# A hybrid decoder layer with a streamed mixture of experts on one core: tokens gathered by single-pass matmuls on split operands, hidden rows turned by transposes, and some expert matrices loaded in two halves

## The chip, the cores and the metric

The kernel runs on one core of a Trainium2 chip. The metric is the device time of one execution in microseconds; the lower the better. "Median" is the median over runs of the same kernel.

## What is computed

One decoder layer for 256 prompt tokens and 8 sample tokens of width 2048: a modulated norm, one input projection, two recurrent mixers, an output projection, and then a mixture of experts with 4 groups of 8 experts, top 1 group and top 2 experts in it. The change lies in the mixture of experts:

```
def hier_moe(h, w_router_group, w_router_expert, w_exp_gate, w_exp_up, w_exp_down):
    hf = h.reshape(B * T, D)
    p_group = softmax(hf @ w_router_group); g_sel = argmax(p_group)
    logits_e = (hf @ w_router_expert) of the chosen group
    top_v, top_i = lax.top_k(logits_e, 2)
    w_top = softmax(top_v) * p_sel
    comb = einsum('nk,nke->ne', w_top, one_hot(top_i, 8))
    for grp in range(4):
        wgt = comb * (g_sel == grp)[:, None]
        hg = einsum('nd,edf->enf', hf, w_exp_gate[grp])      # D = 2048, F = 512
        hu = einsum('nd,edf->enf', hf, w_exp_up[grp])
        hid = silu(hg) * hu * wgt.T[:, :, None]
        out = out + einsum('enf,efd->nd', hid, w_exp_down[grp])
```

All weights are fp32; each of the 32 experts has three matrices of 4 MB.

## The kernel before, in words

The order of work is written out by hand, one instruction list per engine, with semaphores between them. The first half of the time goes to the projections and the mixers. The experts come after that, two at a time, in 16 pairs (`moe_pair`).

**Slots and loads.** Three slots of 4 MB in SBUF form a ring. A pair has six steps, one matrix each: step 0 gate of the first expert, 1 its up matrix, 2 gate of the second expert, 3 down of the first, 4 up of the second, 5 down of the second. Matrix s lies in slot s % 3. All loads are issued by SyncE (`expert_load`, L503) in this order. A load waits on `m_step`, which TensorE raises at the end of each step: the load of a step waits until the step three places before it has been worked through. The first load waits on the output projection's twelfth tile, the second and third on its last tile, since the projection's weights lie there until then.

**Gather.** Each expert takes up to 64 tokens. VectorE makes a matrix `disp` of zeros and ones (`moe_dispatch`, L1832), and TensorE gathers the tokens for both experts of a pair as a matmul of the token rows `h_tok` by `disp` (`moe_gather`, L2691), in four groups of four k. ScalarE (`moe_gather_out`, L1163) and VectorE (L1838) take turns to write the result to `xg`, the stationary operand of the gate and up matmuls (`moe_in`, L2712). The gather for the next pair runs between steps 4 and 5; that for pair 0 runs before and inside step 0, in `moe_pair` with `first=True`. These gathers are fp32 matmuls, which the profile shows as two instructions each.

**Token rows.** `h_tok` is filled with transposed, not yet normalised tokens during the output projection; ScalarE then scales them by the reciprocal norm in two instructions (`tokens_out`, L1138) that lie around the two exponentials of the routing (L1142, L1144). Gather 0 waits for both (`h_norm`) and for the first `disp` (`m_dp`).

**Routing.** VectorE works through a chain of small dependent instructions (L1771 to L1825) that choose group and experts, with the two exponentials on ScalarE in between, and then makes the first `disp`.

**Turn and down.** The hidden rows of an expert (`sg2`) are turned by `moe_turn` (L2734): eight matmuls of 64 by 64 with an identity; ScalarE writes the result to `hid_t` (L1176). `moe_down` (L2725) multiplies by the down matrix, 16 matmuls of 512 columns. ScalarE and VectorE split its result into two parts, `y_hi` and `y_lo`, each in a type that TensorE multiplies in one pass ("fp32r"), and during the next pair `moe_scatter` (L2701, L2702) adds these to the tokens. For the last pair `last_scatter` does it, followed by the final norm and the stores.

GpSimd has little to do around the experts; its last piece of work before them is the sum of squares at L704 and L712.

Of the kernel before, what the change touches and what calls it, by code (L numbers as in the profile page):

```python
# [16 lines left out]
F32 = mybir.dt.float32  # L17
# [46 lines left out]
def hymba_layer(nc, x_prompt, x_sample, state_gla, state_rwkv, state_shift, c_prompt, c_sample,  # L64
# [6 lines left out]
    with ctx:  # L71
# [35 lines left out]
        sizes = (("ring", (MOE_SLOTS - 1) * RING + KD * NT), ("ht", KD * NT), ("g2", 1024), ("pj", NTILE * NT))  # L107
        with ExitStack() as parts:
            ring_r, ht_r, g2_r, pj_r = (parts.enter_context(nc.sbuf_tensor(f"{name}_parts", [P, cols], F32R))
                                  for name, cols in sizes)  # L110
        ring, ht_flat, g2, pj_flat = (sb(name, cols) for name, cols in sizes)
# [11 lines left out]
        ct = sb("ct", KD * CPAD)[:].rearrange("p (k n) -> p k n", n=CPAD)  # L123
        lm = sb("lm", 8 * P)[:].rearrange("p (l n) -> p l n", n=P)
# [8 lines left out]
        ada_row = sb("ada_row", BANK)  # L133
# [106 lines left out]
        most_f, most = room(1), room(1).bitcast(I32)  # L240
        h_tok = room(TC * D).rearrange("p (c k r) -> p c k r", c=TC, r=P)
        xg = room(KD * P).rearrange("p (k s) -> p k s", s=P)
# [4 lines left out]
        hid_t = room(FF).rearrange("p (e c s) -> p e c s", e=2, s=SLOT)  # L247
        disp = room(TC * P).rearrange("p (c s) -> p c s", c=TC)
# [142 lines left out]
        def _(sp):  # L391
# [100 lines left out]
            def expert_load(pair, step, freed=None):  # L492

                if freed is not None:
                    sp.wait_ge(S("m_step"), freed)
                elif step == 0:
                    sp.wait_ge(S("out_ps"), 12)
                else:
                    sp.wait_ge(S("out_ps"), KD)
# [3 lines left out]
                sp.dma_start(wide_slot(step).rearrange("p (k f) -> p k f", f=src.shape[2]), src)\  # L503
                    .then_inc(S(f"m_full{step % 3}"), 16)
# [3 lines left out]
            for step in range(3, STEPS):  # L508
                expert_load(0, step, step - 2)
# [24 lines left out]
        def _(pool):  # L534
# [163 lines left out]
            for k in range(KD):  # L698
# [7 lines left out]
                if k < KD - 1:  # L706
# [3 lines left out]
                    else:  # L710
                        pool.wait_ge(S("sq_acc"), k)
                        pool.tensor_tensor(sq_acc, sq_acc, sq_mid[k % 2], ALU.add).then_inc(S("sq_acc"), 1)  # L712
            pool.wait_ge(S("state_out"), 48)
# [6 lines left out]
        def _(act):  # L720
# [447 lines left out]
            def moe_pair(t, ga):  # L1168
# [72 lines left out]
        def _(dve):  # L1241
# [586 lines left out]
            def moe_dispatch(n, t):  # L1828

                for q in range(2):  # L1830
                    for c in range(TC):
                        last = dve.tensor_scalar(disp[:, c, q * SLOT:(q + 1) * SLOT], slot_no[:, 0, :],  # L1832
# [128 lines left out]
        def _(pe):  # L1961
# [745 lines left out]
            def moe_in(step, e, bank, k0, k1):  # L2707
# [7 lines left out]
                if k1 == KD:  # L2715
                    last.then_inc(S("m_step"), 1)

            def moe_down(step, e):

                w = wide_slot(step).rearrange("p (k f) -> p k f", f=D)  # L2720
                for n in range(2):
                    for c in range(4):
# [4 lines left out]
                    last.then_inc(S("m_step" if n else "m_yb"), 1)  # L2727

            def moe_turn(e):

                for c in range(4):
                    for h in range(2):
# [204 lines left out]
```

## Time and profile before

| | us |
|---|---|
| median of 3 runs | 1876.94 (1876.34 to 1884.71) |
| profiled execution, its own time | 1875.18 |
| its span, first to last instruction | 1873.5 |
| TensorE busy | 1771.7 (95%) |
| VectorE busy | 714.0 (38%) |
| ScalarE busy | 471.0 (25%) |
| GpSimd busy | 212.7 (11%) |

The load queue of SyncE moves 608.45 of the 629.71 MB. On the page, the slices of the span from the 20th to the 39th show 428 to 435 GB/s; these are the experts. A busy TensorE isn't necessarily what bounds such a stretch, since its rows also count time in which an instruction is in the pipeline.

### The profile page before, as it was taken

Reading aid. Unit: us, or ns where it says so; the run is one execution under the profiler, and the core shown is the slowest. Engines: PE = TensorE matmul, PEld = TensorE weight load, DVE = VectorE, ACT = ScalarE, POOL = GpSimd, SP = SyncE. Lnnn points to the kernel's source line nnn. Section 1 sums busy time; section 2 is a strip of 40 time slices with the busy share of each in tenths; the row PEclk is TensorE's granted clock in tenths of the full one; section 3 lists DMA queues with packets and bytes.
Section 4 is the critical chain, followed back from the end, with each engine's and each line's share of the span. In section 5 each row is a group of like instructions: output and inputs, shape, how many; then the busy total and the mean of one; then the engine's idle time right before and its main releaser. Section 6 shows DMA issues by size and latency. Waiting matters only on the chain.

```text
span 1873.5 us, 37855 instructions
## 1 busy us (share of the span) xinstructions
PE 1771.7 (95%) x16527; PEld 1267.9 (68%) x16527; DVE 714.0 (38%) x1523; ACT 471.0 (25%) x842; POOL 212.7 (11%) x295
## 2 busy tenths in 40 slices
PE   5689999999988989999899999999999999999997
PEld 2168779988856666899666656666566665666656
DVE  1145564455673554643222333222322223222234
ACT  3044333444621211344211111111111111111114
POOL 1000000021038780333000000000000000000000
PEclk8889999999999999899999999999999999999997
DMA  9989884674388779342699999999999999999992
GB/s 365 419 304 335 299 309 135 202 254 152 135 310 349 297 301 372 109 146 91 281 431 428 434 431 432 432 430 434 429 434 430 432 432 430 435 428 434 431 432 78
DMA packets 111124, 629.71 MB, mean 336 GB/s; under 512 B 8932, under 2 KB 76956, under 8 KB 81823
## 3 DMA queue, kind: packets, MB, share of 16 engines
q1 hardware_dynamic: 105150, 608.45, 80.1%
q0 software_dynamic: 5120, 17.44, 2.8%
q10 hardware_dynamic: 754, 2.33, 0.4%
q8 instruction: 82, 1.34, 0.3%
q14 instruction: 18, 0.15, 0.0%
HBM read 618.65 MB, written 9.56 MB: 335 GB/s over the span
## 4 chain that ended last, share of the span: by engine, by line
PE 43%; DMA 13%; DVE 1%; issue 0%; ACT 0%; POOL 0%; POOLq 0%; DVEq 0%; ACTq 0%
PE pb L2712 18%; DMA ring<-in_w_exp_up 13%; PE pb L2691 7%; PE pb L2725 6%; PE pb L2701 2%; PE pb L2702 2%; PE pb L2069 2%; PE pb L2070 2%; PE pb L2071 1%; PE pb L2734 1%; PE pb L2607 0%; PE pb L2744 0%; PE pb L2741 0%; PE pb L2614 0%; PE pb L2742 0%
## 5 line engine op out<-in xcount | busy, mean ns | idle before, releaser
L2712 PE MATMUL pb<-ring,pj 128*64 128x256 f32 x4096 | 466.0, 381 | 5.8 <-DMA ring<-in_w_exp_up 5.8
L2712 PEld LDWEIGHTS pb<-ring,pj 128*64 128x64 f32 x4096 | 285.9, 137 | 170.6 <-DMA ring<-in_w_exp_up 19.9
L2069 PE MATMUL pb<-ht_parts,ring_parts 128*128 128x264 f32 x1056 | 309.2, 293 | 7.1 <-DVE ring_parts L1324 6.2
L2070 PE MATMUL pb<-ring_parts 128*128 128x264 f32 x1056 | 301.9, 286 | 0.0
L2071 PE MATMUL pb<-ring_parts 128*128 128x264 f32 x1056 | 301.4, 285 | 0.0
L2725 PE MATMUL pb<-ring,pj 128*64 128x512 f32 x1024 | 226.0, 594 | 0.0
L2069 PEld LDWEIGHTS pb<-ht_parts,ring_parts 128*128 128x128 f32 x1056 | 201.6, 191 | 24.1 <-issue 16.0
L1864 DVE TENSOR_TENSOR pj_parts<-pb,pj_parts 64x512 fp32r<-64x512 f32 x128 | 88.2, 689 | 311.3 <-ACT pj_parts L1186 309.3
L2070 PEld LDWEIGHTS pb<-ring_parts 128*128 128x128 f32 x1056 | 201.8, 191 | 0.0
L2071 PEld LDWEIGHTS pb<-ring_parts 128*128 128x128 f32 x1056 | 200.7, 190 | 0.0
L1324 DVE TENSOR_TENSOR ring_parts<-ring,ring_parts 128x2048 fp32r<-128x2048 f32 x50 | 114.6, 2291 | 173.6 <-ACT ring_parts L790 173.5
L2725 PEld LDWEIGHTS pb<-ring,pj 128*64 128x64 f32 x1024 | 72.2, 137 | 132.0 <-issue 127.8
L2691 PE MATMUL pb<-pj 128*128 128x128 f32 x1088 | 132.5, 280 | 2.9 <-issue 1.7
L790 ACT CAST ring_parts<-ring 128x2048 fp32r<-128x2048 f32 x50 | 95.0, 1901 | 157.9 <-PE pb L2071 157.9
L2691 PEld LDWEIGHTS pb<-pj 128*128 128x128 f32 x1088 | 125.7, 193 | 11.2 <-issue 10.1
L1989 PE MATMUL pb<-ring,ct 128*32 128x512 f32 x768 | 102.0, 654 | 30.6 <-DMA ring<-in_w_ada 27.6
L1186 ACT CAST pj_parts<-pb 64x512 fp32r<-64x512 f32 x128 | 74.2, 580 | 191.0 <-PE pb L2725 189.4
L717 POOL TENSOR_TENSOR pj<-pj,ht 128x512 f32<-128x512 f32 x3 | 3.7, 1271 | 972.5 <-ACT pj L1237 972.5
L1848 DVE SCALAR_TENSOR_TENSOR xt<-pb,mod,xt 128x256 f32<-128x256 f32 x240 | 112.1, 476 | 0.0
L1847 DVE TENSOR_TENSOR misc<-misc,pb 128x8 f32<-128x8 f32 x240 | 36.8, 153 | 123.3 <-PE pb L2702 123.3
L1163 ACT ACTIVATE pj<-pb,rstd 128x112 f32<-128x112 f32 x136 | 37.0, 357 | 168.8 <-PE pb L2691 168.8
L1989 PEld LDWEIGHTS pb<-ring,ct 128*32 128x32 f32 x768 | 21.6, 115 | 77.4 <-issue 41.1
(470 smaller groups left out, 1962.4 us busy)
## 6 DMA issues: line engine op xcount, KB each, us to landing
ring<-in_w_exp_gate SPq DMA_DIRECT2D x32, 4096.0 KB, 17.7
ring<-in_w_exp_up SPq DMA_DIRECT2D x32, 4096.0 KB, 15.5
ring<-in_w_exp_down SPq DMA_DIRECT2D x32, 4096.0 KB, 17.1
ring<-in_w_ada SPq DMA_DIRECT2D x32, 2048.0 KB, 15.2
ring<-in_w_in SPq DMA_DIRECT2D x24, 2048.0 KB, 9.3
pj<-in_w_ada SPq DMA_DIRECT2D x32, 1024.0 KB, 7.8
ring<-in_w_ada_final SPq DMA_DIRECT2D x16, 2048.0 KB, 13.0
ring<-in_w_out SPq DMA_DIRECT2D x8, 2048.0 KB, 8.5
```

The source lines that it names most:

```text
L790: act.copy(w_hi[:, t % 2], weight_tile(ring, in_slot(t), t % 2)).then_inc(S("w_hi"), 1)
L1186: act.copy(y_hi[SLOT * e:SLOT * e + SLOT, (2 * n + h) * BANK:(2 * n + h + 1) * BANK], pb[2 + 2 * e + n][SLOT * h:SLOT * h + SLOT, :]).then ...
L1324: dve.tensor_tensor(weight_tile(ring_r, s, m), weight_tile(ring, s, m), w_hi[:, m].bitcast(F32), ALU.subtract)\
L1848: dve.scalar_tensor_tensor(out=xt[:, k, 0:NP_], in0=out[:, 0:NP_], scalar=mod[:, M_GT2, k, 0:1], in1=xt[:, k, 0:NP_], op0=ALU.mult, op1=AL ...
L1864: dve.tensor_tensor(y_lo[own_rows, cols], pb[2 + 2 * e + b // 2][SLOT * (b % 2):SLOT * (b % 2) + SLOT, :], y_hi[own_rows, cols].bitcast(F3 ...
L1989: last = pe.matmul(pb[7][g * CPAD:(g + 1) * CPAD, :], ct[:, k, :], w[:, j, g * BANK:(g + 1) * BANK], start=(k == 0), stop=(k == KD - 1))
L2069: pe.matmul(out, hi[:, k, :], ht_lo[:, k, :], start=(k == 0), stop=False)
L2070: pe.matmul(out, lo[:, k, :], ht_hi[:, k, :], start=False, stop=False)
L2071: last = pe.matmul(out, hi[:, k, :], ht_hi[:, k, :], start=False, stop=(k == KD - 1))
L2691: last = pe.matmul(pb[bank][:, j * P:(j + 1) * P], h_tok[:, c, 4 * b + j, :], disp[:, c, :], start=(c == 0), stop=(c == TC - 1))
L2712: last = pe.matmul(pb[bank][SLOT * h:SLOT * h + SLOT, e * 256:(e + 1) * 256], xg[:, k, SLOT * e:SLOT * e + SLOT], w[:, k, h * 256:(h + 1) ...
L2725: last = pe.matmul(pb[2 + 2 * e + n][SLOT * h:SLOT * h + SLOT, :], hid_t[:, e, c, :], w[:, c, at:at + BANK], start=(c == 0), stop=(c == 3))
```

## The change

Four edits, all in the experts.

1. **Gather in single passes.** `h_tok` is split into a high part in the one-pass type (written by ScalarE into memory free at that time, `H_HI`) and a low part (`h_lo`, in place). ScalarE writes the high part in five pieces (`H_ORDER`: k 0 to 7 of both token halves, then the rest); GpSimd scales the piece in place and subtracts the high part from it. `disp` is written in the one-pass type. Each gather matmul becomes two, low and high. Gather 0 waits for two pieces, gather 2 for all five.
2. **Turn by transposes.** Four transposes with the whole identity instead of eight 64 by 64 matmuls; ScalarE's copy becomes two.
3. **Pair 0 in halves.** The loads of steps 3 and 4 are issued in two parts of 2 MB: the first part as soon as TensorE has done 8 of 16 k of the matrix in that slot (`m_half`), the second as before. In pair 0 TensorE waits for each part by itself.
4. **Step 5 in halves.** For every pair, the down matrix of the second expert is loaded in two parts, both issued where the one load was; `moe_down` then takes the first two of its four chunks for all columns, and after that the other two.

```diff
+        H_HI = [[(range(0, 8), lm_r[:]), (range(8, 12), ct_r[:]), (range(12, KD), ada_r[:])],
+                [(range(0, 8), ht_r[:, D + P:D + P + 1024]), (range(8, KD), ht_r[:, D + P + 1024:2 * D + P])]]
+        H_ORDER = [(0, 0), (1, 0), (0, 1), (0, 2), (1, 1)]
...
-            def expert_load(pair, step, freed=None):
+            def expert_load(pair, step, freed=None, early=None):
-                if freed is not None:
+                if early is not None:
+                    sp.wait_ge(S("m_half"), early)
+                elif freed is not None:
                     sp.wait_ge(S("m_step"), freed)
...
-                sp.dma_start(wide_slot(step).rearrange("p (k f) -> p k f", f=src.shape[2]), src)\
-                    .then_inc(S(f"m_full{step % 3}"), 16)
+                dst = wide_slot(step).rearrange("p (k f) -> p k f", f=src.shape[2])
+                half = src.shape[1] // 2
+                if early is not None:
+                    sp.dma_start(dst[:, 0:half], src[:, 0:half]).then_inc(S(f"m_early{step}"), 16)
+                    sp.wait_ge(S("m_step"), freed)
+                    sp.dma_start(dst[:, half:], src[:, half:]).then_inc(S(f"m_full{step % 3}"), 16)
+                elif step == STEPS - 1:
+                    sp.dma_start(dst[:, 0:half], src[:, 0:half]).then_inc(S("m_part"), 16)
+                    sp.dma_start(dst[:, half:], src[:, half:]).then_inc(S(f"m_full{step % 3}"), 16)
+                else:
+                    sp.dma_start(dst, src).then_inc(S(f"m_full{step % 3}"), 16)
...
             for step in range(3, STEPS):
-                expert_load(0, step, step - 2)
+                expert_load(0, step, step - 2, step - 2 if step < STEPS - 1 else None)
...
+            pool.wait_ge(*once("rs_mid"))
+            pool.wait_ge(S("h2t_evac"), KD)
+            for i, (c, part) in enumerate(H_ORDER):
+                ks, mem = H_HI[c][part]
+                at = slice(ks[0], ks[-1] + 1)
+                pool.wait_ge(S("h_norm"), i + 1)
+                pool.tensor_scalar(h_tok[:, c, at, :], h_tok[:, c, at, :], ms_tok[:, c:c + 1], None, ALU.mult).then_inc(S("h_scaled"), 1)
+                pool.wait_ge(S("h_scaled"), i + 1)
+                pool.tensor_tensor(h_lo[:, c, at, :], h_tok[:, c, at, :], mem.bitcast(F32).rearrange("p (k r) -> p k r", r=P),
+                                   ALU.subtract).then_inc(S("h_low_out"), 1)
...
-            def tokens_out(c):
-                act.wait_ge(*once("rs_mid"))
-                act.wait_ge(S("h2t_evac"), KD)
-                act.activation(h_tok[:, c], h_tok[:, c], ACT.Identity, scale=ms_tok[:, c:c + 1]).then_inc(S("h_norm"), 1)
-            tokens_out(0)
+            def tokens_out(c, part):
+                ks, mem = H_HI[c][part]
+                act.activation(mem.rearrange("p (k r) -> p k r", r=P), h_tok[:, c, ks[0]:ks[-1] + 1, :], ACT.Identity,
+                               scale=ms_tok[:, c:c + 1]).then_inc(S("h_norm"), 1)
+            act.wait_ge(*once("rs_mid"))
+            act.wait_ge(S("h2t_evac"), KD)
+            for c, part in H_ORDER[0:2]:
+                tokens_out(c, part)
             act.wait_ge(*once("rt_d1"))
             act.activation(g_exp, g_exp, ACT.Exp).then_inc(once("rt_e1")[0], 1)
+            for c, part in H_ORDER[2:4]:
+                tokens_out(c, part)
             act.wait_ge(*once("rt_d2"))
             act.activation(e2, e2, ACT.Exp).then_inc(once("rt_e2")[0], 1)
-            tokens_out(1)
+            tokens_out(*H_ORDER[4])
...
                 for j in range(4):
+                    k = 4 * b + j
                     for c in range(TC):
-                        last = pe.matmul(pb[bank][:, j * P:(j + 1) * P], h_tok[:, c, 4 * b + j, :], disp[:, c, :],
-                                         start=(c == 0), stop=(c == TC - 1))
+                        pe.matmul(pb[bank][:, j * P:(j + 1) * P], h_lo[:, c, k, :], disp_r[:, c, :], start=(c == 0), stop=False)
+                        last = pe.matmul(pb[bank][:, j * P:(j + 1) * P], h_hi(c, k), disp_r[:, c, :], start=False, stop=(c == TC - 1))
...
             def moe_turn(e):
                 for c in range(4):
-                    for h in range(2):
-                        r = slice(SLOT * h, SLOT * h + SLOT)
-                        last = pe.matmul(pb[6][r, e * 256 + c * SLOT:e * 256 + (c + 1) * SLOT], sg_in_rows[r, e, c, :],
-                                         ident[r, r], start=True, stop=True)
+                    last = pe.transpose(pb[6][0:SLOT, c * P:(c + 1) * P], sg_in_rows[:, e, c, :], ident[:])
...
                 def hidden_out(e):
-                    act.copy(hid_t[:, e], pb[6][:, e * 256:(e + 1) * 256].rearrange("p (c s) -> p c s", s=SLOT))\
-                        .then_inc(S("m_ht"), 1)
+                    turned = pb[6][0:SLOT, :].rearrange("p (c h s) -> p h c s", h=2, s=SLOT)
+                    act.copy(hid_t[0:SLOT, e], turned[:, 0])
+                    act.copy(hid_t[SLOT:P, e], turned[:, 1]).then_inc(S("m_ht"), 1)
...
+                pe.wait_ge(S("m_part"), (t + 1) * 16)
+                pe.wait_ge(S("m_ht"), t * 2 + 2)
+                moe_down(5, 1, (0, 1))
                 moe_full(t, 5)
-                pe.wait_ge(S("m_ht"), t * 2 + 2)
-                moe_down(5, 1)
+                moe_down(5, 1, (2, 3))
...
             def moe_pe(ps):
                 pe.wait_ge(S("m_dp"), ps * 17 + 1)
                 if isinstance(ps, int):
-                    pe.wait_ge(S("h_norm"), TC)
+                    pe.wait_ge(S("h_low_out"), 2)
```

## Rows read from the trace of the kernel before

**Rows 1.** Windows: stretch, length, engines' busy us, TensorE clock, DMA share, GB/s.
```profile
912.00:922.00 10.00, 10.00 (x86) 7.36 (x85) 1.25 (x2) 1.09 (x4) 0.00 (x0) 1.00 0.08 31
922.00:932.00 10.00, 10.00 (x89) 6.58 (x87) 1.37 (x8) 2.31 (x4) 0.00 (x0) 1.00 0.69 266
990.00:1049.00 59.00, 58.69 (x466) 37.35 (x464) 17.47 (x56) 8.71 (x21) 0.00 (x0) 1.00 1.00 430
```

**Rows 2.** Timeline of SyncE's issues in pairs 0 and 1: start, length.
```profile
924.42 0.33 SPq L503 DMA_DIRECT2D ring<-in_w_exp_down  x1
940.84 0.33 SPq L503 DMA_DIRECT2D ring<-in_w_exp_down  x1
```

**Rows 3.** The chain that ended last, in order of time: start, length.
```profile
932.70 15.71 DMA ring<-in_w_exp_up
...
991.43 15.24 DMA ring<-in_w_exp_up
...
1807.29 15.29 DMA ring<-in_w_exp_up
...
1822.62 7.13 PE pb L2712 x64
1829.75 3.77 PE pb L2691 x32
1833.52 1.09 PE pb L2734 x16
```

**Rows 4.** Timeline of TensorE in pair 0: start, length, instructions merged.
```profile
905.83 3.53 PE L2691 MATMUL pb<-pj 128*128 128x128 f32 x16 [1.66 <-issue]
...
916.44 1.95 PE L2712 MATMUL pb<-ring,pj 128*64 128x256 f32 x16
...
929.91 0.44 PE L2744 MATMUL pb<-ident,pj 128*128 128x128 f32 x2
...
936.04 1.16 PE L2734 MATMUL pb<-ident,pj 64*64 64x64 f32 x16
...
948.45 7.13 PE L2712 MATMUL pb<-ring,pj 128*64 128x256 f32 x64 [0.78 <-DMA ring<-in_w_exp_up]
```

**Rows 5.** Timeline of VectorE in the routing.
```profile
896.60 0.17 DVE L1779 TENSOR_TENSOR pj<-pj 128x12 f32<-128x12 f32 x1
...
900.52 0.16 DVE L1795 TENSOR_TENSOR pj<-pj 128x3 f32<-128x3 f32 x1
...
904.98 0.74 DVE L1832 TENSOR_SCALAR pj<-misc,pj 128x64 f32<-128x64 f32 x4
```

**Rows 6.** Timeline of ScalarE: the first token scaling.
```profile
895.93 2.00 ACT L1138 ACTIVATE pj<-pj,misc 128x2048 f32<-128x2048 f32 x1
```

**Rows 7.** Timeline of GpSimd (POOL) and of VectorE at 658 us.
```profile
658.55 1.26 POOL L659 TENSOR_TENSOR ring<-ring 128x512 f32<-128x512 f32 x1
...
658.71 1.66 DVE L1645 TENSOR_TENSOR ring<-ring,lm 128x512 f32<-128x512 f32 x1
...
666.80 0.68 DVE L1645 TENSOR_TENSOR ring<-ring,lm 128x512 f32<-128x512 f32 x1
```

**Rows 8.** Groups of GpSimd instructions: busy us, mean ns, idle before.
```profile
L683 POOL TENSOR_TENSOR ring_parts<-ring,ring_parts 128x2048 fp32r<-128x2048 f32 x2 | 9.0, 4538 | 0.0
...
L709 POOL COPY pj<-pj 128x264 f32<-128x264 f32 x1 | 2.2, 2204 | 1.2 <-ACT pj L1105 1.2
...
L592 POOL COPY g<-ident 16x1024 f32<-16x1024 f32 x1 | 1.0, 1032 | 0.1
```

**Rows 9.** Weight loads of one line: ns min/median/max, first and last start, forms.
```profile
L2071 PEld LDWEIGHTS pb<-ring_parts x1056: 187/188/330, 106.7 to 891.5; 128*128 128x128 f32 x176
...
L2071 PEld LDWEIGHTS pb<-ring_parts,g_parts x16: 93/94/95, 119.9 to 125.3; 128*16 128x16 f32 x16
```

**Rows 10.** Windows, as in the first group: 2 MB loads early in the kernel.
```profile
50.00:60.00 10.00, 7.85 (x54) 4.22 (x47) 1.83 (x5) 0.90 (x2) 0.00 (x0) 1.00 1.01 419
```

More of the change, by code:

```diff
@@ L1831, in moe_dispatch @@
                     for c in range(TC):
-                        last = dve.tensor_scalar(disp[:, c, q * SLOT:(q + 1) * SLOT], slot_no[:, 0, :],
+                        last = dve.tensor_scalar(disp_r[:, c, q * SLOT:(q + 1) * SLOT], slot_no[:, 0, :],
                                                  slots[:, c, bass.ds(t * 2 + q, 1)], None, ALU.is_equal)
@@ L2705, in moe_full, with moe_in @@
                 pe.wait_ge(S(f"m_full{step % 3}"), (t * 2 + step // 3 + 1) * 16)
-            def moe_in(step, e, bank, k0, k1):
+            def moe_in(step, e, bank, k0, k1, early=False):
                 w = wide_slot(step).rearrange("p (k f) -> p k f", f=FF)
@@ L2716, in moe_in, with moe_down @@
                     last.then_inc(S("m_step"), 1)
-            def moe_down(step, e):
+                elif early:
+                    last.then_inc(S("m_half"), 1)
+            def moe_down(step, e, cs):
                 w = wide_slot(step).rearrange("p (k f) -> p k f", f=D)
                 for n in range(2):
-                    for c in range(4):
+                    for c in cs:
                         for h in range(2):
@@ L2740, in moe_places @@
                 for c in range(TC):
-                    pe.matmul(pb[6][:, 0:2], disp[:, c, :], comb[:, c, bass.ds(i * 2, 2)], start=(c == 0), stop=False)
+                    pe.matmul(pb[6][:, 0:2], disp_r[:, c, :].bitcast(F32), comb[:, c, bass.ds(i * 2, 2)], start=(c == 0), stop=False)
                 pe.matmul(pb[6][:, 0:2], own_slot, comb[0:NS, TC, bass.ds(i * 2, 2)], start=False, stop=True)
                 for c in range(TC):
-                    last = pe.transpose(pb[7][:, c * P:(c + 1) * P], disp[:, c, :], ident[:])
+                    last = pe.transpose(pb[7][:, c * P:(c + 1) * P], disp_r[:, c, :].bitcast(F32), ident[:])
                 last.then_inc(S("m_wt"), 1)
@@ L2774, in moe_pair @@
                 moe_full(t, 1)
-                moe_in(1, 0, 1, 0, 6)
-                if not first:
+                if first:
+                    moe_in(1, 0, 1, 0, 8, early=True)
+                    moe_in(1, 0, 1, 8, 11)
+                else:
+                    moe_in(1, 0, 1, 0, 6)
                     moe_scatter(t, range(8, 12))
-                moe_in(1, 0, 1, 6, 11)
-                if not first:
+                    moe_in(1, 0, 1, 6, 11)
                     moe_scatter(t, range(12, KD))
@@ L2790, in moe_pair @@
                 moe_in(2, 1, 0, 8, KD)
-                moe_full(t, 3)
+                if first:
+                    pe.wait_ge(S("m_early3"), 16)
+                else:
+                    moe_full(t, 3)
                 pe.wait_ge(S("m_ht"), t * 2 + 1)
@@ L2797, in moe_pair @@
                     pe.wait_ge(S("m_add"), (t - 1) * KD + KD)
-                moe_down(3, 0)
-                moe_full(t, 4)
-                moe_in(4, 1, 1, 0, KD)
+                if first:
+                    moe_down(3, 0, (0, 1))
+                    moe_full(t, 3)
+                    moe_down(3, 0, (2, 3))
+                    pe.wait_ge(S("m_early4"), 16)
+                    moe_in(4, 1, 1, 0, 8)
+                    moe_full(t, 4)
+                    moe_in(4, 1, 1, 8, KD)
+                else:
+                    moe_down(3, 0, range(4))
+                    moe_full(t, 4)
+                    moe_in(4, 1, 1, 0, KD)
                 pe.wait_ge(S("m_wte"), t + 1)
```

24 lines of the change are left out of this document (16 added, 8 removed).

## The prediction, made before the result was known

> **What bounds the kernel.** I read the page's slices first: from the 20th on, the load queue and TensorE both look full, so the question there is which of the two waits for the other. The windows answer it [rows 1]: a whole pair from 990 to 1049 us moves 430 GB/s at a DMA share of 1.00, and TensorE is idle for 0.31 us of 59. The chain of waits shows the same pattern once per pair [rows 3]: the load of the second expert's up matrix is issued, TensorE catches up and waits for it. Issues at 991.43 and 1807.29 are 14 pairs apart, so a pair takes 58.28 us, and one 4 MB matrix takes 58.28 / 6 = 9.71 us of the queue. So from the fourth load of pair 0 to the last load, time is bytes over a full queue; a faster TensorE wins nothing there. What can move the end is (a) when the queue becomes full for good, in pair 0, (b) what TensorE does after the last up matrix has landed, (c) the rate of the queue itself.
>
> For (a), windows and issue times [rows 1, 2]: from 912 to 922 us the queue moves 31 GB/s, since three matrices fill three slots and the fourth load is issued only at 924.42, when TensorE is through with matrix 0. From 922 to 932 it moves 266 GB/s, that is 2.66 MB, or 6.2 us at 431 GB/s: bytes run from about 925.8, 1.4 us after the issue. This lead of 1.4 us is what a load needs so that the queue doesn't run dry.
>
> For (b): the last up matrix lands at 1807.29 + 15.29 = 1822.58. From there the chain runs through TensorE alone [rows 3]: 7.13 us of the up matrix, four gathers of 1.89 and a turn of 1.09, then the last down matrix at about 1838.4. No load shows up in it any more.
>
> **Part 1, halves in pair 0.** The first half of matrix 3 now goes out when TensorE has done 8 of 16 k of matrix 0, at 916.44 + 1.87 = 918.3 instead of 924.42 [rows 2, 4]. Bytes would run 919.7 to 924.6; the second half (issued near 924.4) 925.8 to 930.7; matrix 4's halves (issued near 927.8 and at 932.7 [rows 3]) follow without a gap to 940.4. Matrix 5 still needs the slot of matrix 2, issued at 940.84 less what TensorE gained by then (d): bytes from 942.25 - d. Before, they began at 925.8 + 2 x 9.71 = 945.25. So the idle queue is worth 3.0 + d, not the 4.9 us of half a slot, because matrix 5 becomes the late one. The same happens once more: matrix 4 of pair 1 was issued at 991.43, after TensorE waited 0.78 in pair 0 [rows 3, 4]; now at 991.43 - 0.78 - 2d = 989.3, while the queue wants it at 942.25 - d + 5 x 9.71 - 1.4 = 988.75. That gives back 0.6. Bounds of this part: 0 to -4.9; taken -3.0 - d + 0.6.
>
> **Part 2, the gather.** Before, a gather is 16 instructions; 32 take 3.77 us on the chain, so 118 ns each [rows 3] (the very first 16 took 3.53 us [rows 4]). After, it is again 16: eight (k, token half) pairs times low and high part. Each loads 128 columns of weights. For this one-pass type the load takes 188 ns for 128 columns and 94 for 16 [rows 9], (188 - 94) / 112 = 0.84 ns a column, so 107 ns for 128: the weight load alone sets a spacing of 107 ns, whatever the pass costs. So a gather goes from 1.89 to between 1.71 and 1.89 us; I take 0.05 saved each, 0.2 per pair. No row shows this type with 128 moving columns; the rivals below hold both ends.
>
> **Part 3, the turn.** It was 16 instructions, 1.09 us on the chain [rows 3] (1.16 with its tail [rows 4]); two transposes take 0.44 with the last one's way through the array [rows 4], so four take at most 0.88, and 0.47 at a gather instruction's 118 ns: 0.2 to 0.6 saved, taken 0.45. The evacuation is two ScalarE copies instead of one; the down matmuls come 3.6 us later, so it stays hidden. With the gathers d = 0.65 at matrix 2, and the tail (b) is 0.65 shorter.
>
> **Part 4, the last down matrix in two parts.** TensorE never waits for it in the rows, so it wins nothing. It adds 16 loads, the halves of pair 0 two more. Bound of the cost: 2 MB loads of 8 KB runs moved 419 GB/s over a full queue [rows 10] against 430 [rows 1], 0.13 us for 2 MB; at 18 to 20 smaller loads 0 to 2.5 us. The runs here are 16 KB, so I take 0.8.
>
> **Part 5, high and low parts of the tokens, and who pays.** ScalarE's work is as before: 4,096 elements, only cut into five pieces (2.00 us for 2,048 [rows 6]). New are ten GpSimd instructions, for each piece a scaling and a subtraction. Prices [rows 8]: 1.03 us for a copy of 1,024 elements, 4.54 us for a subtraction of 2,048 into the one-pass type, so 2.3 for 1,024 and 1.2 for 512. Sum: 3 x (1.03 + 2.3) + 2 x (0.6 + 1.2) = 13.6 us, plus 0.8 for the gaps. They start when ScalarE has the first piece, at 895.93 + 1.1 = 897.05. Alone they would be ready in time: the two pieces that gather 0 waits for at about 904.1, against the gather at 905.83; the rest by 911.5, against gather 2 at 914.5.
>
> But they run beside the routing on VectorE [rows 5], a dependent chain from 896.60 to 905.72 whose last step, the dispatch, is what gather 0 has waited for (904.98 + 0.74). About 20 of its instructions read two SBUF operands. How such an instruction stands beside GpSimd is shown at 658 us [rows 7]: the VectorE instruction takes 0.68 alone; started 0.16 us behind a GpSimd one it took 1.66 and ended at 660.37, 0.56 after GpSimd's end at 659.81. It stood still until GpSimd was through. One-input GpSimd work takes part too: a copy of 264 elements took 2.20 us where 1,024 can take 1.03 [rows 8]. So a VectorE instruction gets in between two GpSimd ones, finishes in 0.1 us, and its successor meets the next. I followed the chain with one such instruction per gap: the exponent that ScalarE waits for (900.52 [rows 5]) comes at about 909.3, after eight GpSimd instructions; the last piece then waits for ScalarE behind it, and its two GpSimd instructions (3.4 us) fall on the rest of the chain; dispatch ends near 917. Delay of gather 0: 11 us. Bounds: 0 (no such lock for small operands), 7 (only subtractions hold, two VectorE instructions per gap), 13.6 (every GpSimd instruction in full). I take 11, the reading nearest to those rows.
> The Trainium skill, page "SBUF — State Buffer", section "Who interferes with whom", calls this an exclusive lock for the whole instruction against any GpSimd instruction that reads SBUF. By that rule the scalings count as well, and the delay is 11; by the rows at 658 us alone [rows 7], which show two-input work, 7 to 8. The trace agrees as far as it goes: 1.66 against 0.68 us.
>
> **Sum.** Everything in pair 0 follows gather 0, and the queue was idle only until 925.8, so a delay D costs D - 3.0 - d at matrix 5. With D = 11: +11 - 3.0 - 0.65 + 0.6 (pair 1) - 0.65 (tail) + 0.8 (split) = +8.1 us. The profiled execution was 1875.18 us (span 1873.5), 1.8 under the median of 1876.94; +8.1 on these gives 1883.3 for such an execution and 1885 for the median.
>
> **Rivals.**
> *The routing isn't held (chance 0.20).* D = 0 to 0.7: the sum is -3.65 + 0.6 - 0.65 + 0.8 = -2.9, so 1874. For it: routing operands are 12 to 96 elements, and only 512-element ones are shown held [rows 7]. Against: a held instruction waits however short it is. It decides when D is under about 3.
> *The one-pass gather is really cheaper (0.10).* If weight loads hide better than 107 ns and a matmul costs half of the 118 ns, a gather saves 0.94, so four of them 3.7, 3.5 more than assumed, once by matrix 5 and once in the tail, and pair 1 gives nothing back. With D = 11 that is +8.1 - 3.5 - 3.5 - 0.6 = +0.5, 1877; with D = 0 it is -2.9 - 7.6 = -10.5, 1866. The weight loads [rows 9] speak against it.
> The Trainium skill, "TensorE: Matmul & The Clock Gate", section "Back-to-back issue gap", gives about 81 ns for 128 columns. By it 16 matmuls would be 1.30 us, an estimate from that page, and the time about 1880 with D = 11; the measured 118 ns [rows 3] disagree, though for another type.
> *The other side: the short one-pass matmul costs more than the one it replaces (0.05).* Its place is the four gathers of each pair. TensorE has 0.31 us of slack per pair [rows 1] plus 0.9 from two turns, so it decides above (1.89 + 0.3) / 16 = 137 ns. At twice 107 ns a gather takes 3.4: 6.1 more per pair, 4.9 beyond the slack, times 15: about +73, 1950.
> *GpSimd and VectorE hold each other longer than followed here (0.05):* D = 14 and over, 1888 and more.
>
> **Chances.** The forecast has 0.60, with its own range 1880 to 1889. Faster by over 0.5% (below 1867.6; 0.5% is about what a measurement of this kernel tells from no change): 0.08, from the cheap gather without a delay and an unheld routing with a better start. Slower by over 0.5% (above 1886.3): a third of the forecast, 0.2, and the last two rivals, together 0.30. Between: 0.62. The range 1872 to 1890 takes in the forecast, the unheld routing and most of the cheap gather, and leaves about 0.15 out.
>
> **What would show it.** Right: VectorE's routing rows stretched to 1 us and more beside GpSimd rows; gather 0 near 917; fourth load near 929; a pair still 58.2 to 58.4 us; a gather still 1.7 to 1.9 us. Wrong: gather 0 at 906 (the lock step), gathers of 1.0 or 3.4 us (part 2), a pair above 58.6 (part 4, or TensorE as the bound).

## The result and the profile after

The changed kernel takes 1885.8 us (median of 20 runs, 1879.18 to 1891.16), the kernel before 1877.8 (20 runs, 1874.26 to 1884.71): the medians differ by 8.0 us. The ratio is 1.0039 with a 95% interval of 1.0029 to 1.0049, which is 5.4 to 9.2 us. Forecast were 1885 and, as the likeliest of three outcomes (0.62), a change of less than 0.5% either way. The profiled execution took 1886.5 us, span 1884.6, 11.1 more than the span before.

Not all of these 11.1 us come from the change. SyncE's timeline gives a mark that lies ahead of everything changed, the issue of the second expert load. In the kernel before:

```profile
891.89 0.35 SPq L503 DMA_DIRECT2D ring<-in_w_exp_up  x1
```

The same view of the kernel after (start, length):

```profile
894.70 0.34 SPq L526 DMA_DIRECT2D ring<-in_w_exp_up  x1
...
934.02 0.33 SPq L519 DMA_DIRECT2D ring<-in_w_exp_down  x1
939.97 0.33 SPq L521 DMA_DIRECT2D ring<-in_w_exp_down  x1
943.42 0.33 SPq L519 DMA_DIRECT2D ring<-in_w_exp_up  x1
...
955.89 0.33 SPq L523 DMA_DIRECT2D ring<-in_w_exp_down  x1
```

The mark itself moved by 2.81 us, a difference between two executions of the same code; 8.3 us remain, close to the 8.0 of the medians. From here on, times are counted from the mark. The fourth load, whose first half should have gone out 6 us earlier, now goes out at 39.32 instead of 32.53 [rows 2]; matrix 5 at 61.19 instead of 48.95. So in pair 0 everything is late. Two things make it so.

**The first: VectorE is held.** Timeline of GpSimd after:

```profile
900.10 2.85 POOL L741 TENSOR_SCALAR pj<-pj,misc 128x1024 f32<-128x1024 f32 x1 [4.36 <-ACT lm_parts L1169]
903.04 2.34 POOL L743 TENSOR_TENSOR pj_parts<-pj,lm_parts 128x1024 fp32r<-128x1024 f32 x1
905.36 2.84 POOL L741 TENSOR_SCALAR pj<-pj,misc 128x1024 f32<-128x1024 f32 x1
908.28 2.35 POOL L743 TENSOR_TENSOR pj_parts<-pj,ht_parts 128x1024 fp32r<-128x1024 f32 x1
...
913.68 1.55 POOL L741 TENSOR_SCALAR pj<-pj,misc 128x512 f32<-128x512 f32 x1
```

and of VectorE in the same stretch, eight of the rows of the routing:

```profile
900.22 1.10 DVE L1828 TENSOR_TENSOR pj<-pj 128x96 f32<-128x96 f32 x1
...
902.57 0.18 DVE L1821 TENSOR_TENSOR pj<-pj 128x24 f32<-128x24 f32 x1
...
903.22 2.20 DVE L1817 TENSOR_TENSOR pj<-pj 128x24 f32<-128x24 f32 x1
905.45 1.05 DVE L1818 SCALAR_TENSOR_TENSOR pj<-pj,misc 128x24 f32<-128x24 f32 x1
...
906.97 0.16 DVE L1833 TENSOR_TENSOR pj<-pj 128x3 f32<-128x3 f32 x1
...
908.39 2.28 DVE L1843 TENSOR_TENSOR pj<-pj 128x24 f32<-128x24 f32 x1
...
914.77 0.52 DVE L1863 TENSOR_SCALAR pj<-pj 128x64 f32<-128x64 f32 x1
915.32 2.57 DVE L1870 TENSOR_SCALAR pj_parts<-misc,pj 128x64 fp32r<-128x64 f32 x4
```

Rows that took 0.18 to 0.25 us before now take 1 to 2.3 (L1828, L1817, L1818, L1843), and the dispatch 2.57 instead of 0.74 [rows 5]. Read the ends against GpSimd's: 908.39 + 2.28 = 910.67, and the subtraction ends at 910.63. A subtraction holds until its end. A scaling doesn't hold such a two-input row that long: 900.22 + 1.10 = 901.32, while the scaling runs until 902.95, and the two-input row at 902.57 takes 0.18 beside it. One row reads differently: the one-input row at 914.77 took 0.52 instead of 0.20. It began 1.09 us into a scaling of 512 elements (913.68 + 1.55 = 915.23) and ended with it, at 915.29; e2 and e4 show the same. How long a scaling holds one-input rows is therefore not settled here. Over their normal lengths the held rows (with L1844, 0.63) have 8.4 us more; gather 0 starts 23.30 us after the mark instead of 13.94 [rows 4], 9.36 late.

**The second: TensorE runs at the lower of its two clock levels for longer.** Timeline of TensorE after:

```profile
911.84 0.64 PE L2718 MATMUL pb<-pj,mstrict 128*128 128x32 f32 x2 [8.40 <-DVE pj L1847]
...
918.00 0.45 PE L2730 MATMUL pb<-pj_parts 128*128 128x128 f32 x1 [3.81 <-issue]
...
922.91 0.45 PE L2730 MATMUL pb<-pj_parts 128*128 128x128 f32 x1 [1.27 <-ACT pj L1200]
...
926.49 3.68 PE L2751 MATMUL pb<-ring,pj 128*64 128x256 f32 x16
...
930.38 0.27 PE L2730 MATMUL pb<-pj_parts 128*128 128x128 f32 x1
930.49 0.27 PE L2731 MATMUL pb<-pj_parts,ht_parts 128*128 128x128 f32 x1
```

and windows (stretch, length, busy us of the engines, TensorE clock, DMA share, GB/s):

```profile
905.00:912.00 7.00, 0.16 (x1) 0.16 (x1) 6.36 (x16) 3.17 (x6) 6.92 (x4) 0.58 0.99 426
912.00:930.00 18.00, 12.92 (x58) 10.75 (x58) 5.08 (x13) 1.09 (x4) 9.61 (x6) 0.50 0.21 89
930.00:940.00 10.00, 10.00 (x87) 7.35 (x87) 0.62 (x1) 2.50 (x6) 0.00 (x0) 1.00 0.51 188
990.00:1049.00 59.00, 59.00 (x457) 37.23 (x454) 17.03 (x53) 9.52 (x24) 0.00 (x0) 1.00 1.00 430
```

From 912 to 930 the granted clock is 0.50, that is 1.2 GHz. Gather 0, gather 1 and the first 16 up matmuls run at it (3.68 us where 1.95 is normal [rows 4]); before, only gather 0 did. The five routing matmuls too: with them the gap in VectorE's routing in which it waits for their result is 1.65 us instead of 0.61. These 1.0 us and the 8.4 of the held rows make up the 9.36, to 0.1.

The chain of waits after, where the pairs are steady and from the last up load on:

```profile
1060.78 16.03 DMA ring<-in_w_exp_up
1118.88 16.29 DMA ring<-in_w_exp_up
...
1819.22 16.29 DMA ring<-in_w_exp_up
1835.56 7.13 PE pb L2751 x64
...
1846.41 0.46 PE pb L2774 x4
...
1850.39 7.04 PE pb L2766 x32
```

A pair takes (1819.22 - 1118.88) / 12 = 58.36 us against 58.28 [rows 3]; the queue is still full (430 GB/s in the last window), and TensorE now waits about 1.8 us a pair (1.86 for the last up matrix, 0.36 before). The last up matrix lands at 1835.51, 940.81 after the mark instead of 930.69: +10.1. From the end of that matrix's matmuls (1835.56 + 7.13 = 1842.69) to the last down matrix's first it takes 7.70 us instead of 8.63; before, that first matmul stood here in the chain (the end before it, 1822.62 + 7.13 = 1829.75, is in [rows 3]):

```profile
1838.38 7.04 PE pb L2725 x32
```

### The profile page after: what moved, and what is told of

Same layout as the page of the kernel before. It is cut to its first block, busy times and chain, and to the rows that moved or that the text cites. A ratio compares the mean times of both kernels' runs of the same rounds, so it can differ in the third digit from the quotient of the medians.

```text
span 1884.6 us, 37196 instructions
## 1 busy us (share of the span) xinstructions
PE 1751.3 (93%) x16143; PEld 1248.6 (66%) x16143; DVE 724.3 (38%) x1523; ACT 483.1 (26%) x877; POOL 233.5 (12%) x305
## 4 chain that ended last, share of the span: by engine, by line
PE 44%; DMA 12%; DVE 1%; issue 0%; ACT 0%; POOL 0%; POOLq 0%; DVEq 0%; ACTq 0%
PE pb L2751 19%; DMA ring<-in_w_exp_up 12%; PE pb L2766 7%; PE pb L2730 3%; PE pb L2731 3%; PE pb L2740 2%; PE pb L2741 2%; PE pb L2107 2%; PE pb L2108 1%; PE pb L2109 1%; PE pb L2774 0%; PE pb L2645 0%; PE pb L2783 0%; PE pb L2780 0%; PE pb L2652 0%
## 5 line engine op out<-in xcount | busy, mean ns | idle before, releaser
L2730 PE MATMUL pb<-pj_parts 128*128 128x128 f32 x544 | 127.8, 281 | 5.1 <-issue 3.8
L2730 PEld LDWEIGHTS pb<-pj_parts 128*128 128x128 f32 x544 | 106.5, 196 | 12.6 <-issue 12.6
L2731 PE MATMUL pb<-pj_parts,ht_parts 128*128 128x128 f32 x272 | 76.0, 279 | 0.0
```

Source lines behind the costliest of these rows:

```text
L2730: pe.matmul(pb[bank][:, j * P:(j + 1) * P], h_lo[:, c, k, :], disp_r[:, c, :], start=(c == 0), stop=False)
L2731: last = pe.matmul(pb[bank][:, j * P:(j + 1) * P], h_hi(c, k), disp_r[:, c, :], start=False, stop=(c == TC - 1))
```

## Experiments

Each was compared with the kernel before on its own chip; before stood at 1877.2 to 1877.5 us (25 to 33 runs). The table is worked out from the timelines and chains of one profiled execution each; "mark" is the issue of the second expert load. The fourth load is a half where pair 0 has halves, else whole.

| kernel | gather 0 after the mark | from gather 0 to the fourth load | last up matrix lands after the mark | steady pair | median us | ratio to before |
|---|---|---|---|---|---|---|
| before | 13.94 | 18.59 (whole) | 930.69 | 58.28 | 1877.8 | |
| after | 23.30 | 16.02 | 940.81 | 58.36 | 1885.8 | 1.0039 [1.0029, 1.0049] |
| e1_no_split | 13.84 | 12.73 | 929.84 | 58.36 | 1875.85 | 0.9987 [0.9976, 0.9998] |
| e2_split_only | 23.30 | 21.76 (whole) | 942.99 | 58.28 | 1888.08 | 1.0053 [1.0034, 1.0073] |
| e3_no_pool | 13.99 | 15.14 | 931.50 | 58.37 | 1878.97 | 1.0013 [0.9999, 1.0026] |
| e4_load5_whole | 23.49 | 19.44 | 945.60 | 58.30 | 1886.15 | 1.0039 [1.0022, 1.0056] |
| e5_halves_only | 13.90 | 12.66 | 928.16 | 58.27 | 1874.97 | 0.9990 [0.9976, 1.0004] |
| e6_warm | 20.96 | 14.43 | 937.83 | 58.36 | 1884.57 | 1.0029 [1.0012, 1.0046] |
| e7_best | 13.85 | 12.61 | 928.30 | 58.30 | 1874.37 | 0.9985 [0.9972, 0.9998] |
| e8_best_warm | 15.29 | 11.02 | 927.63 | 58.28 | 1872.59 | 0.9976 [0.9962, 0.9991] |
| e9_hold_all | 18.00 | 12.82 | 934.48 | 58.37 | 1880.76 | 1.0016 [1.0001, 1.0032] |
| e10_scalings | 17.13 | 14.47 | 934.81 | 58.36 | 1879.28 | 1.0012 [0.9997, 1.0027] |
| e12_four_first | 14.74 | 12.69 | 930.33 | 58.37 | 1876.06 | 0.9993 [0.9978, 1.0008] |
| e13_hold_same | 22.30 | 12.64 | 938.37 | 58.37 | 1886.82 | 1.0059 [1.0041, 1.0077] |

### One part out, one part alone

**e1: the change without the one-pass gather.**

```diff
-                        pe.matmul(pb[bank][:, j * P:(j + 1) * P], h_lo[:, c, k, :], disp_r[:, c, :], start=(c == 0), stop=False)
-                        last = pe.matmul(pb[bank][:, j * P:(j + 1) * P], h_hi(c, k), disp_r[:, c, :], start=False, stop=(c == TC - 1))
+                        last = pe.matmul(pb[bank][:, j * P:(j + 1) * P], h_tok[:, c, k, :], disp[:, c, :],
+                                         start=(c == 0), stop=(c == TC - 1))
...
-            for i, (c, part) in enumerate(H_ORDER):
...
-                pool.tensor_scalar(h_tok[:, c, at, :], h_tok[:, c, at, :], ms_tok[:, c:c + 1], None, ALU.mult).then_inc(S("h_scaled"), 1)
-                pool.tensor_tensor(h_lo[:, c, at, :], h_tok[:, c, at, :], mem.bitcast(F32).rearrange("p (k r) -> p k r", r=P), ALU.subtract).then_inc(S("h_low_out"), 1)
```

> The changed kernel with its first edit undone: tokens scaled in place by ScalarE in two instructions, fp32 gather, no GpSimd work; turn by transposes and all halves stay. Theory (GpSimd holds VectorE's routing, and gather 0 waits for its end): gather 0 comes about 14 us after the issue of the second up load again, as before (13.9 us; 23.3 in the changed kernel), the halves then win their 3 us, and the time is 2 to 4 us below the kernel before. Rival (the halves and the smaller loads cost the 8 us): it stays 5 to 9 us above the kernel before.

1875.85 us, 10 below the change. The other three edits together are worth a little (the interval is 0.9976 to 0.9998).

**e2: the one-pass gather alone**, put into the kernel before (the same lines with the signs turned round).

> The kernel before with the first edit alone: tokens split into high and low parts, one-pass gathers; old turn, whole loads. Theory: gather 0 is 9 to 10 us late, TensorE comes out of it at its lower clock level and loses 3 more, and nothing gives any of it back: 10 to 13 us above the kernel before, so slower than the whole change. Rival (the halves and smaller loads cost the time): 0 to 2 us above the kernel before.

1888.08: this edit alone accounts for the slowdown. Its median lies above that of the whole change, with intervals that overlap; in the profiled executions its last up matrix lands 2.2 us later. The table shows the same late gather 0 (23.30).

**e3: the change without the ten GpSimd instructions.** The low part is left out; the matmuls that read it read the high part a second time.

```diff
-            for i, (c, part) in enumerate(H_ORDER):
...
-                pool.tensor_scalar(h_tok[:, c, at, :], h_tok[:, c, at, :], ms_tok[:, c:c + 1], None, ALU.mult).then_inc(S("h_scaled"), 1)
-                pool.tensor_tensor(h_lo[:, c, at, :], h_tok[:, c, at, :], mem.bitcast(F32).rearrange("p (k r) -> p k r", r=P), ALU.subtract).then_inc(S("h_low_out"), 1)
...
-                        pe.matmul(pb[bank][:, j * P:(j + 1) * P], h_lo[:, c, k, :], disp_r[:, c, :], start=(c == 0), stop=False)
+                        pe.matmul(pb[bank][:, j * P:(j + 1) * P], h_hi(c, k), disp_r[:, c, :], start=(c == 0), stop=False)
```

> The changed kernel without the ten GpSimd instructions; the matmuls that read the low part read the high part a second time, so the low part is left out and the high one counted twice, with the same number and shape of matmuls. Theory: the routing takes 9.1 us again, gather 0 stands at its old place, and the time is 3 to 5 us below the kernel before, a little better than the version with the fp32 gather, since its gathers are 0.1 us shorter. Rival (ScalarE's five pieces or the doubled matmuls cost the time): gather 0 late all the same, 5 us or more above the kernel before.

Gather 0 is back at 13.99, so GpSimd is what delays it. But 1878.97 is 3.1 above e1, where the expectation had it a little below; the two intervals don't overlap. In the profiles the way from gather 0 to the fourth load takes 15.14 instead of 12.73. There is a second cost, and it isn't GpSimd's.

**e4: the change with the last down matrix loaded whole.**

```diff
-                elif step == STEPS - 1:
-                    sp.dma_start(dst[:, 0:half], src[:, 0:half]).then_inc(S("m_part"), 16)
-                    sp.dma_start(dst[:, half:], src[:, half:]).then_inc(S(f"m_full{step % 3}"), 16)
```

> The changed kernel with the last down matrix of each pair loaded as one again. Theory (the smaller loads cost the full queue some 0.08 us per pair, 58.36 against 58.28): about 1.2 us below the changed kernel, a pair at 58.28. Rival 1 (two parts win time because TensorE can start on the first): it is slower than the changed kernel. Rival 2: no difference, and 58.36 is something else.

The time doesn't show it (1886.15; an interval of 0.0034 can't resolve 1.2 us). The steady pair does: 58.30 instead of 58.36. In e4's profiled execution the lower clock level lasted longer still (19.44 us to the fourth load).

**e5: the halves of pair 0 alone.**

```diff
             for step in range(3, STEPS):
-                expert_load(0, step, step - 2)
+                expert_load(0, step, step - 2, step - 2 if step < STEPS - 1 else None)
```

> The kernel before with the halves in the first pair alone. By the prediction's terms: fifth matrix 3.0 us earlier, 0.6 given back in pair 1, so 2.4 less than before: 1875. Rival (the end doesn't depend on when pair 0 fills the queue): no change, 1877.3.

1874.97, 2.5 below before, and the last up matrix lands 2.53 earlier, against a forecast of 2.4. The interval of the ratio (0.9976 to 1.0004) takes in no change, so it is the landing that shows the gain. Matrix 5 is issued at 48.97 after the mark as before (48.95); what is won is that its bytes no longer queue behind matrices 3 and 4.

**e7: halves and turn**, without the gather and the split load.

> The changed kernel without the one-pass gather and without the split of the last down matrix: halves in the first pair and the turn by transposes remain. Theory A (the split costs 0.06 to 0.08 us a pair at the full queue): a pair of 58.28 to 58.30 us, and 1875.85 - 1.0 = 1874.9, below the kernel before. Rival (the split costs nothing): a pair of 58.36 us, 1875.9.

1874.37, and pairs of 58.30. Beside e1 the pair shows the price of the split load, 0.06 to 0.08 us. Chain of e1 (with the split), then of e8, which has e7's loads:

```profile
1751.59 16.23 DMA ring<-in_w_exp_up
1809.94 16.23 DMA ring<-in_w_exp_up
```

```profile
1687.69 16.14 DMA ring<-in_w_exp_up
1745.96 16.15 DMA ring<-in_w_exp_up
1804.24 16.16 DMA ring<-in_w_exp_up
```

58.35 against 58.27 and 58.28. Every kernel of the table with the split has 58.36 or 58.37, every one without it 58.27 to 58.30.

### What holds VectorE, and for how long

**e9: the ten instructions without the data.** e1 plus ten GpSimd instructions of the same form into memory that nothing reads.

```diff
+            pool.wait_ge(S("h_norm"), 1)
+            for i, (c, part) in enumerate(H_ORDER):
+                rows = h_tok[:, 0, ks[0]:ks[-1] + 1, :]
+                pool.tensor_scalar(flat[:, at:at + cols].rearrange("p (k r) -> p k r", r=P), rows, ms_tok[:, c:c + 1], None, ALU.mult).then_inc(S("h_scaled"), 1)
+                pool.wait_ge(S("h_scaled"), i + 1)
+                pool.tensor_tensor(mem.rearrange("p (k r) -> p k r", r=P), rows, rows, ALU.subtract).then_inc(S("h_low_out"), 1)
```

> The changed kernel without the one-pass gather (that is, halves, turn and the last down matrix in parts, at 1875.85), plus ten GpSimd instructions of the same form and sizes as the scalings and subtractions, from the first token scaling on, into memory that nothing reads. Theory A (the ten hold VectorE's routing): gather 0 starts 8.5 to 9.4 us later, and the time is 1875.85 + 9 = 1885. Rival (the gather waited for the low parts or for ScalarE's order): nobody waits for these ten, 1876.

Half of what was expected: gather 0 was 4.16 later than in e1, 1880.76. These instructions began 6.26 us after the mark instead of 5.40, the subtractions took 1.9 instead of 2.34, and other routing instructions met them. Either the size depends on that, or half of the delay had another cause.

**e13: the same at the same place.** ScalarE scales in pieces of 1,024, so GpSimd begins at 5.41; the subtraction reads two tensors.

```diff
-                act.activation(h_tok[:, c], h_tok[:, c], ACT.Identity, scale=ms_tok[:, c:c + 1]).then_inc(S("h_norm"), 1)
+                for ks in (slice(0, 8), slice(8, KD)):
+                    act.activation(h_tok[:, c, ks, :], h_tok[:, c, ks, :], ACT.Identity, scale=ms_tok[:, c:c + 1]).then_inc(S("h_norm"), 1)
...
-                pool.tensor_tensor(mem.rearrange("p (k r) -> p k r", r=P), rows, rows, ALU.subtract).then_inc(S("h_low_out"), 1)
+                pool.tensor_tensor(mem.rearrange("p (k r) -> p k r", r=P), flat[:, at:at + cols].rearrange("p (k r) -> p k r", r=P), rows, ALU.subtract).then_inc(S("h_low_out"), 1)
```

> As the run with ten unused GpSimd instructions (1880.76, gather 0 late by 4.15 us), but started where the changed kernel starts them (ScalarE scales the tokens in pieces of 1,024, so the first GpSimd instruction begins 5.4 us after the second load's issue instead of 6.3) and with the subtraction reading two different tensors, as there. Theory A (holding by such instructions is the whole delay, and its size depends on where the routing's instructions meet them): gather 0 is 8.7 to 9.4 us late, 1884 to 1885. Rival (about half of the changed kernel's delay has another cause, such as the dispatch in the one-pass type or the wait for the low parts): 4 us again, 1880 to 1881.

VectorE's timeline in e13:

```profile
904.36 1.85 DVE L1814 TENSOR_TENSOR pj<-pj 128x24 f32<-128x24 f32 x1
906.25 1.05 DVE L1815 SCALAR_TENSOR_TENSOR pj<-pj,misc 128x24 f32<-128x24 f32 x1
...
909.19 1.93 DVE L1840 TENSOR_TENSOR pj<-pj 128x24 f32<-128x24 f32 x1
...
915.61 2.41 DVE L1867 TENSOR_SCALAR pj<-misc,pj 128x64 f32<-128x64 f32 x4
```

The pattern of the changed kernel is back, in the same places, with fp32 gathers, and no gather waits for GpSimd: 8.46 us later than in e1, a little under the forecast of 8.7 to 9.4, and 1886.82 (6 runs; forecast 1884 to 1885; the profiled execution took 1885.29). The dispatch is held here too, though it writes fp32, so its one-pass type isn't the reason. Gather 0 comes 1.0 us earlier than in the changed kernel (22.30 against 23.30), which fits the shorter subtractions (2.00 us instead of 2.34 for the large ones), behind which three of the four rows above wait. So holding is the whole delay, as far as these rows tell; a start 0.85 us earlier and a subtraction 0.1 longer made the difference between 4 and 8.

**e10: the five scalings alone.**

```diff
-                pool.wait_ge(S("h_scaled"), i + 1)
-                pool.tensor_tensor(mem.rearrange("p (k r) -> p k r", r=P), rows, rows, ALU.subtract).then_inc(S("h_low_out"), 1)
```

> As the run with all ten unused GpSimd instructions, but the five scalings alone, back to back (about 11.7 us). Theory A, from the changed kernel's rows (a held VectorE instruction goes on 1.1 us after a scaling of 2.85 us has begun): gather 0 is 3 to 4 us late, 1879. Rival, a scaling holds as long as it runs: gather 0 is 6 us or more late, 1882 and up. Second rival, a scaling with one large input holds nothing: 1876.

1879.28, gather 0 3.29 later than in e1. GpSimd and VectorE in e10:

```profile
900.89 2.85 POOL L743 TENSOR_SCALAR lm<-pj,misc 128x1024 f32<-128x1024 f32 x1 [5.21 <-ACT pj L1169]
903.73 2.84 POOL L743 TENSOR_SCALAR ht<-pj,misc 128x1024 f32<-128x1024 f32 x1
```

```profile
900.99 1.04 DVE L1811 TENSOR_TENSOR pj<-pj 128x24 f32<-128x24 f32 x1
902.07 0.18 DVE L1812 SCALAR_TENSOR_TENSOR pj<-pj,misc 128x24 f32<-128x24 f32 x1
...
903.37 0.18 DVE L1812 SCALAR_TENSOR_TENSOR pj<-pj,misc 128x24 f32<-128x24 f32 x1
...
903.80 1.08 DVE L1815 TENSOR_TENSOR pj<-pj 128x24 f32<-128x24 f32 x1
```

A scaling of 2.85 us holds VectorE until 902.03, its first 1.14 us; then VectorE's two-input rows run at 0.18 beside it until the next begins. For two-input rows the rival of a hold as long as the instruction is out.

### What the clock level costs, and when it comes back

**e6: the change with unused matmuls in TensorE's idle time.**

```diff
+            pe.wait_ge(*once("rt_d1"))
+            keep_busy(10)
             pe.wait_ge(*once("routed"))
...
+            keep_busy(4)
             pe.wait_ge(*once("cap_ready"))
```

> The changed kernel with fourteen unused fp32 matmuls of 432 columns on TensorE: ten in the 8.4 us in which it waits for the held routing, four in the 3.8 us ahead of gather 0. Theory A: the lower clock level (0.50 from 912 to 930 us in the changed kernel) follows from TensorE standing idle; then gather 0, gather 1 and the first up matmuls run at full clock, the five routing matmuls too, and the time falls by 1.0 + 3.3 = 4.3 us, to about 1881.5. Theory B: the one-pass gathers themselves don't keep the full level; the dummies then win about 1 us, 1885, and the granted clock falls again during the gathers.

Timeline of TensorE in gather 1 of e6:

```profile
918.80 0.28 PE L2739 MATMUL pb<-pj_parts 128*128 128x128 f32 x1
918.91 0.34 PE L2740 MATMUL pb<-pj_parts,ht_parts 128*128 128x128 f32 x1
919.05 0.42 PE L2739 MATMUL pb<-pj_parts 128*128 128x128 f32 x1
```

The idle time ahead of gather 0 is gone and gather 0 ran at the full level (spacing 0.11 us), but at the start of gather 1, about 0.4 us after a pause of 1.27 us, the clock fell, and it stayed down until 925.8. So the long idling ahead of gather 0 isn't the only reason for the lower level. Gather 0 came 2.34 us earlier than in the change. About 1.0 of that is the routing matmuls at the full level; the rest comes with VectorE, which reached the dispatch earlier beside GpSimd and was held there for less (1.36 us instead of 2.57). So e6 doesn't price the clock alone. From gather 0 to the fourth load: 14.43, between 16.02 and 12.7. The median of 1884.57 is near theory B's 1885, but its interval overlaps that of the change.

**e12: e3 with gathers 0 and 1 of pair 0 as fp32 matmuls.** This swaps the type of these two gathers alone.

```diff
+                        if four:
+                            last = pe.matmul(pb[bank][:, j * P:(j + 1) * P], h_hi(c, k).bitcast(F32), disp_r[:, c, :].bitcast(F32),
+                                             start=(c == 0), stop=(c == TC - 1))
+                            continue
```

> The run without GpSimd instructions (1878.97; low parts left out), with gathers 0 and 1 of the first pair as fp32 matmuls of the high parts instead of two one-pass matmuls each. Theory A (one-pass gathers leave the clock at its lower level, fp32 ones bring it back): granted clock 1.00 from the end of gather 0, fourth load 2.5 us earlier after the second load's issue, 1876.5. Rival (the level comes back on its own some time after the idle): no change, 1879.

Windows of the same stretch, e3 and then e12:

```profile
915.00:920.00 5.00, 5.00 (x26) 3.93 (x27) 0.63 (x1) 0.00 (x0) 0.00 (x0) 0.50 0.27 118
```

```profile
915.00:920.00 5.00, 4.97 (x42) 4.06 (x43) 0.62 (x1) 0.00 (x0) 0.00 (x0) 1.00 0.26 111
```

0.50 against 1.00, and 15.14 against 12.69 us to the fourth load; the medians lie 2.9 apart (1878.97, 1876.06), with intervals that overlap. Over all profiles whose gather 0 ran wholly or mostly at the lower level: with fp32 gathers the clock is back by gather 1 in seven of eight (before, e1, e5, e7, e9, e12, e13), with one-pass gathers in none of four (after, e2, e3, e4). The eighth is e10, where an fp32 gather 1 ran at the lower level as well; why isn't settled. Nor did e3 and e12 enter gather 0 alike: in e12's profiled execution the clock had already fallen during the routing matmuls, ahead of anything that differs, and gather 0 came 0.75 us later. That the type decides is therefore likely, not shown.

**e8: e7 with two unused matmuls ahead of gather 0.**

> As the run before, with two unused fp32 matmuls of 432 columns on TensorE between the routing matmuls and gather 0. Theory A (TensorE's 1.66 us of idling ahead of gather 0 puts it at the lower clock level): gather 0 takes 2.05 us instead of 3.65, fourth load 1.6 us earlier, 1873.3. Rival (the level has other reasons, or comes and goes by the run): no change, 1874.9.

Timeline of TensorE in e8:

```profile
905.21 3.01 PE L2702 MATMUL pb<-mod,ident 128*128 128x432 f32 x4
908.06 1.95 PE L2721 MATMUL pb<-pj 128*128 128x128 f32 x16
```

Gather 0 takes 1.95 instead of 3.54 us (e7), about as theory A has it. But the unused matmuls ran at the lower level themselves, 3.01 us in a gap of 1.66, and gather 0 started 1.44 later. The fourth load gains 0.15. 1872.59 is the lowest median here, 0.0024 below before (0.0009 to 0.0038); that it beats e7 isn't shown.

## Why the prediction was right, and where it wasn't

The time was right, and so was the mechanism: GpSimd holds VectorE's routing, gather 0 waits for its end, and the rest of pair 0 follows. The sum was less so. Two terms were off by about 2 and 3 us, in opposite directions, so that the total came within 1 us is in part luck.

- **Part 5, the delay of gather 0: 11 forecast, 9.36 measured.** The mechanism is shown (e3 takes the delay away, e13 brings it back without the data). Inside the step two things were mis-sized. A scaling of 1,024 elements takes 2.85 us, not the 1.03 read off a copy of 16 partitions [rows 8]; the subtraction's 2.3 was right (2.34). And a scaling holds two-input rows for 1.1 of its 2.85 us only. The two errors nearly cancel: about 1 us held per scaling was what the sum used. The path was another too. The sum had the row that ScalarE's exponent waits for 8.8 us late, after eight GpSimd instructions (909.3 against 900.52), and 2.2 us of delay behind it. Measured, that row (906.97 after) is 3.6 us late, after three, and the other 5.7 come behind it: the second subtraction, the routing matmuls and the dispatch. Of the last piece only the scaling falls on the chain, on the dispatch; its subtraction came too late. The Trainium skill, "SBUF — State Buffer", section "Who interferes with whom", has the lock for the whole instruction; here the measurement decides: so for subtractions, and for scalings not (two-input rows, e10).
- **The clock was missing.** From gather 0 to the fourth load it takes 16.02 where kernels with fp32 gathers and halves take 12.6 to 12.8 (but for e10, at the lower level for longer, and e8, whose gather 0 ran at the full one): +3.3 us, and 1.0 more in the routing matmuls, which is in the 9.36. The rows said that gather 0 ran at the lower level after 1.66 us of idling [rows 4]; that a later gather 0 comes after 8 us of idling, and that the cheaper matmul might leave the level low, was not asked.
- **Part 1, the halves: -3.0 and +0.6 forecast, -2.5 measured alone (e5).** Right.
- **Part 2, the gather: 0.05 us saved each forecast.** Right in size: at the full level the spacing is 0.11 us (930.38 to 930.49), which fits the 107 ns that the forecast put on the weight load. That the load sets it is argued; no run varies it. The Trainium skill, "TensorE: Matmul & The Clock Gate", section "Back-to-back issue gap", would have about 81 ns for 128 columns; the rows don't agree. Gathers and the turn of the tail together save 0.93 against 0.65.
- **Part 3, the turn: right** (0.46 on the chain; 0.45 forecast to be saved of 1.09, 0.63 measured). Ahead of the last landing it wins nothing: e7 lands 0.14 after e5.
- **Part 4, the last down matrix: right in kind, mis-sized.** 0.08 us a pair, 1.2 over 15, against 0.8. No run shows a gain from it.

In the rows: 9.36 + 3.3 (clock) - 0.5 (TensorE earlier by the turn, matrix 5) - 3.0 (queue no longer behind matrices 3 and 4) + 1.2 (split) = 10.4, where the landing shows 10.1; less 0.9 in the tail, and 0.9 by which the last fp32 matmuls ran at the higher clock level in this execution (eight of them in 0.93 us where it was 1.81; e4, with the same code there, has 1.81, and e6, e9 and e13 have 0.93): 8.3, as the profiles show. These last 0.9 were in no term of the forecast either. Of the rivals, the unheld routing is out, and so are the cheaper and the dearer matmul; nothing speaks for a hold of 14 us.

What stays open: why the clock came back late in e10, what decides when it comes back, and whether subtractions alone would make most of the delay; that run wasn't made.

## What to carry to other kernels

Work moved to an idle engine isn't free when its instructions stop another engine's: look at who stands still while it runs, not at how idle it is. A chain of short dependent instructions is a bad neighbour, since each can be caught anew, and its delay jumps (4 or 8 us here, for nearly the same ten instructions). And when an engine is made to wait, price the clock level at which it starts again.

## What the hardware showed that wasn't expected

- A GpSimd scaling by a column (128 x 1,024, 2.85 us) stops VectorE's two-input rows for its first 1.1 us; a GpSimd subtraction (2.34 us) does so to its end.
- One-input VectorE work is held too: a dispatch of four 128 x 64 rows beside a subtraction took 2.57 us (after) and 2.41 (e13) instead of 0.74.
- In e6 the granted clock fell from 1.00 to 0.50 within gather 1, although gather 0 had run at the full level and the pause between the two was 1.27 us.
- Two 2 MB loads in place of one of 4 MB cost 0.06 to 0.08 us a pair at a full queue.
